# Seven block products in place of eight in the projections of forgetting attention

### What is the reference?

```python
def odd_layer(x, norm_g, w_in, b_forget, w_out):       # x: 512 x 2048
    hn = rmsnorm(x, norm_g)
    proj = hn @ w_in                                    # 2048 x (4*2048 + 16), f32
    q, k, v, z, f_logit = jnp.split(proj, cuts, axis=-1)
    log_f = jax.nn.log_sigmoid(f_logit + b_forget)
    o = forgetting_attention(q, k, v, log_f)            # 16 heads of 128, causal softmax
    o = o * jax.nn.silu(z)
    return x + o @ w_out
```

### Which lines change?

Heads 1 to 15 (units 0 to 14 compute them) take their four tiles as two pairs, (q, k) and (v, gate). A pair is a 2 x 2 block product: two halves of the inner dimension, two tiles of outputs, and two halves of 256 tokens. It is computed as seven products of blocks of 1024 x 128 with 256 columns, each with three matmuls for 128 of the inner dimension, so 168 matmuls of 256 columns stand for 96 of 512. The weight operands are blocks or differences of blocks, which VectorE forms in the raw buffers (T1 to T4, instructions of 1024 columns); ScalarE rounds seven operands for a pair, GpSimd makes six of the seven low parts and VectorE one (`l1`). The products' sums go through the two banks of a pair, with parts taken out by ScalarE (`x1`, `x5`, `x2`, `c21`) and VectorE (`c12`, `c22`, `c11`). The sums of activations are formed once, by the `fold_...` functions, before unit 0. The heads' results go to HBM (`mixed`) after each unit and come back before the output projection, as their place in the SBUF now holds folded activations. The raw weights have four buffers (four blocks of a pair) where there were two.

The core of the diff (removed lines, declarations and the last unit left out; the removed functions stand above):

```diff
+        w7_acts = ((half_k(act_hi[:, 0:HK, :], 0), half_k(act_lo[:, 0:HK, :], 0)),
+                   (s1_hi, s1_lo),
+                   (s2_hi, s2_lo),
+                   (s4_hi, s4_lo),
+                   (half_k(act_hi[:, 0:HK, :], 1), half_k(act_lo[:, 0:HK, :], 1)),
+                   (half_k(act_hi[:, HK:KT, :], 0), half_k(act_lo[:, HK:KT, :], 0)),
+                   (half_k(act_hi[:, HK:KT, :], 1), half_k(act_lo[:, HK:KT, :], 1)))
...
+        def fold_whole(dve, q):
+            t = fold_t[q]
+            if q == 0:
+                fold_dve.start(0)
+            for name, k, half in (("x11", 0, 0), ("x21", 0, 1), ("x22", 1, 1), ("x12", 1, 0)):
+                if q and name == "x22":
+                    fold_dve.wait(dve, "l10", 0)
+                if q and name == "x12":
+                    fold_pool.wait(dve, "l40", 0)
+                fold_dve.mark(nc.vector.tensor_tensor(t[name], part_of(act_hi, q, k, half).bitcast(F32),
+                                                      part_of(act_lo, q, k, half).bitcast(F32), ALU.add), f"{name}{q}")
+        def fold_sums(dve, q):
+            F, t = fold_dve, fold_t[q]
+            F.wait(dve, f"x12{q}", 0)
+            F.mark(nc.vector.tensor_tensor(t["x22"], t["x21"], t["x22"], ALU.add), f"s1{q}")
+            F.wait(dve, f"s1{q}", 0)
+            F.mark(nc.vector.tensor_tensor(t["x21"], t["x11"], t["x21"], ALU.subtract), f"s3{q}")
+            F.wait(dve, f"s3{q}", 0)
+            F.mark(nc.vector.tensor_tensor(t["x11"], t["x22"], t["x11"], ALU.subtract), f"s2{q}")
+            F.wait(dve, f"s2{q}", 0)
+            F.mark(nc.vector.tensor_tensor(t["x12"], t["x12"], t["x11"], ALU.subtract), f"s4{q}")
+            fold_act.wait(dve, f"h1{q}", 0)
+            F.mark(nc.vector.tensor_tensor(s1_lo[:, 4 * q:4 * q + 4, :], t["x22"],
+                                           s1_hi[:, 4 * q:4 * q + 4, :].bitcast(F32), ALU.subtract), f"l1{q}")
...
+        W7_ROLES = ({"11": 0, "21": 1, "12": 2, "22": 3}, {"11": 3, "21": 1, "12": 2, "22": 0})
+        W7_SOURCE = ("11", "11", "11", "22", "12", "21", "11")
+        W7_POOL = (0, 2, 3, 4, 5, 6)
+        x1, x5, x2 = (w7_x[:, j, :] for j in range(3))
...
+        def w7_sync(sp):
+            def fetch(p, role, pp):
+                n = p * 2 + (N_TILES + (role[1] == "2"))
+                h = int(role[0] == "2")
+                sp.dma_start(w7_buffer(pp, role).rearrange("p k c -> p (k c)"),
+                             stream[bass.ds(n, 1), h, :, :].rearrange("a p w -> (a p) w")).then_inc(w7_loaded[role], 16)
+            def pair(u, pp):
+                p = at_pair(u, pp)
+                if not first_pair(u, pp):
+                    w7_prep.wait(sp, "T3", p - 1)
+                    sp.wait_ge(w7_lo, p * 6 - 3)
+                fetch(p, "11", pp)
+                if not first_pair(u, pp):
+                    sp.wait_ge(w7_lo, p * 6 - 2)
+                fetch(p, "12", pp)
+                if not first_pair(u, pp):
+                    sp.wait_ge(w7_lo, p * 6)
+                fetch(p, "21", pp)
+                fetch(p, "22", pp)
...
+        def w7_product(pe, u, par, pp, i):
+            p = at_pair(u, pp)
+            b, d = w7_banks(pp)
+            dst = (b, d, b, d, b, d, b)[i]
+            slot = w7_slot(par, pp, i)
+            if i == 1:
+                w7_prep.wait(pe, "l1", p)
+            else:
+                pe.wait_ge(w7_lo, p * 6 + (W7_POOL.index(i) + 1))
+            if i == 0:
+                if first_pair(u, pp):
+                    pe.wait_ge(evac_act, N_ODD + 3 - ODD_SHIFT)
+                else:
+                    w7_out.wait(pe, "c11", p - 1)
+            elif i == 1:
+                if first_pair(u, pp):
+                    pe.wait_ge(evac_act, N_ODD + 4 - ODD_SHIFT)
+                    fold_dve.wait(pe, "l11", 0)
+                else:
+                    w7_part.wait(pe, "c21", p - 1)
+            else:
+                if i < 5:
+                    w7_part.wait(pe, ("x1", "x5", "x2")[i - 2], p)
+                else:
+                    w7_out.wait(pe, ("c12", "c22")[i - 5], p)
+                if first_pair(u, pp) and i < 4:
+                    fold_pool.wait(pe, ("l21", "l41")[i - 2], 0)
+                if first_pair(u, pp) and i == 4:
+                    fold_dve.wait(pe, "l31", 0)
+            hi, lo = w7_acts[i]
+            first = i in (0, 1, 5)
+            for j in range(HK):
+                pe.matmul(dst, w_hi[:, slot, j, :], hi[:, j, :], start=first and j == 0, stop=False,
+                          skip_group_check=True)
+                pe.matmul(dst, w_lo[:, slot, j, :], hi[:, j, :], start=False, stop=False, skip_group_check=True)
+                mm = pe.matmul(dst, w_hi[:, slot, j, :], lo[:, j, :], start=False, stop=j == HK - 1,
+                               skip_group_check=True)
+            mm.then_inc(w7_pe, 1)
+        def w7_cast(act, u, par, pp, i):
+            p = at_pair(u, pp)
+            if i in (0, 3, 5):
+                act.wait_ge(w7_loaded[W7_SOURCE[i]], p * 16 + 16)
+            else:
+                w7_prep.wait(act, {1: "T1", 2: "T2", 4: "T3", 6: "T4"}[i], p)
+            if first_pair(u, pp) and i < W7_RING:
+                act.wait_ge(pe_half, 2 * (N_ODD + 2) + i + 1)
+            else:
+                act.wait_ge(w7_pe, p * 7 + (i - 3))
+            nc.scalar.activation(w_hi[:, w7_slot(par, pp, i), :, :], w7_buffer(pp, W7_SOURCE[i]),
+                                 ACT.Copy).then_inc(w7_hi, 1)
+        def w7_part_out(act, u, pp, name):
+            p = at_pair(u, pp)
+            b, d = w7_banks(pp)
+            scale = 1.0 if pp else ODD_SCALE
+            if name == "x1":
+                w7_part.start(p)
+                act.wait_ge(w7_pe, p * 7 + 1)
+                w7_part.mark(nc.scalar.activation(x1, b, ACT.Copy, scale=scale), name)
+            elif name == "x5":
+                act.wait_ge(w7_pe, p * 7 + 2)
+                w7_part.mark(nc.scalar.activation(x5, d, ACT.Copy), name)
+            elif name == "x2":
+                act.wait_ge(w7_pe, p * 7 + 3)
+                w7_part.mark(nc.scalar.activation(x2, b, ACT.Copy), name)
+            else:
+                act.wait_ge(w7_pe, p * 7 + 7)
+                w7_part.mark(nc.scalar.activation((at_q_in, at_v_in)[pp][:, HT:T], b, ACT.Copy, scale=scale), name)
+                w7_part.finish()
+        def w7_sum_out(dve, u, pp, name):
+            p = at_pair(u, pp)
+            b, d = w7_banks(pp)
+            second = (at_k_in, at_gate)[pp]
+            if name == "c12":
+                w7_out.start(p)
+                if pp:
+                    dve.wait_ge(mixed_stored, u * 16 + 16)
+                w7_part.wait(dve, "x2", p)
+                dve.wait_ge(w7_pe, p * 7 + 4)
+                w7_out.mark(nc.vector.tensor_tensor(second[:, 0:HT], d, x2, ALU.add), name)
+            elif name == "c22":
+                dve.wait_ge(w7_pe, p * 7 + 5)
+                w7_out.mark(nc.vector.tensor_tensor(second[:, HT:T], b, x5, ALU.add), name)
+            else:
+                dve.wait_ge(w7_pe, p * 7 + 6)
+                w7_out.mark(nc.vector.scalar_tensor_tensor(
+                    out=(at_q_in, at_v_in)[pp][:, 0:HT], in0=d, scalar=1.0 if pp else ODD_SCALE, in1=x1,
+                    op0=ALU.mult, op1=ALU.add), name)
+                w7_out.finish()
+        def w7_vector(dve, u, par, pp, name):
+            p, K, tt = at_pair(u, pp), w7_prep, nc.vector.tensor_tensor
+            b11, b21, b12, b22 = (w7_buffer(pp, r) for r in ("11", "21", "12", "22"))
+            if name == "T1":
+                K.start(p)
+                dve.wait_ge(w7_lo, p * 6 + 1)
+                dve.wait_ge(w7_loaded["12"], p * 16 + 16)
+                K.mark(tt(b11, b12, b11, ALU.subtract), name)
+            elif name == "T2":
+                K.wait(dve, "l1", p)
+                dve.wait_ge(w7_loaded["22"], p * 16 + 16)
+                K.mark(tt(b11, b22, b11, ALU.subtract), name)
+            elif name == "T3":
+                K.mark(tt(b12, b22, b12, ALU.subtract), name)
+            elif name == "T4":
+                dve.wait_ge(w7_lo, p * 6 + 2)
+                dve.wait_ge(w7_loaded["21"], p * 16 + 16)
+                K.mark(tt(b11, b21, b11, ALU.subtract), name)
+                K.finish()
+            else:
+                slot = w7_slot(par, pp, 1)
+                dve.wait_ge(w7_hi, p * 7 + 2)
+                K.mark(tt(w_lo[:, slot, :, :], b11, w_hi[:, slot, :, :].bitcast(F32), ALU.subtract), name)
+        def w7_gpsimd(pool):
+            def unit(u, par):
+                for pp in range(2):
+                    for i in W7_POOL:
+                        slot = w7_slot(par, pp, i)
+                        pool.wait_ge(w7_hi, at_pair(u, pp) * 7 + (i + 1))
+                        for k0 in (0, HK // 2):
+                            part = slice(k0, k0 + HK // 2)
+                            last = nc.gpsimd.tensor_tensor(w_lo[:, slot, part, :],
```

(204 more changed lines are left out.)

350 lines of the change are left out of this document (232 added, 118 removed).

### Where does the old version spend its time?

How to read it: one execution, slowest core, us unless ns; L and a number is a source line. 1 busy time by engine, 2 the same in 40 slices (tenths; PEclk the granted TensorE clock), 3 DMA queues, 4 the chain that set the end, 5 groups by cost and what they waited for, 6 DMA issues and landing times.

```text
span 2983.8 us, 47371 instructions
## 1 busy us (share of the span) xinstructions
PE 2930.7 (98%) x18318; PEld 2361.9 (79%) x18318; DVE 1230.7 (41%) x1811; ACT 1185.7 (40%) x1604; POOL 1275.3 (43%) x973
## 2 busy tenths in 40 slices
PE   8999999999999999999999999999999999999998
PEld 6777777777777887777787777887888888888887
DVE  7565555334434128777823343123222222222312
ACT  6433444255655223333334563234333233333422
POOL 1223332433334546766643334444444444444543
PEclk9999999999999999999999999999999999999999
DMA  5111111322223443233342233433322232322343
GB/s 217 59 59 59 58 53 58 92 80 78 70 71 97 156 127 103 88 100 99 95 141 85 92 106 121 148 119 100 95 91 92 88 91 89 97 88 91 96 127 115
DMA packets 94390, 290.17 MB, mean 97 GB/s; under 512 B 10288, under 2 KB 16560, under 8 KB 93248
## 3 DMA queue, kind: packets, MB, share of 16 engines
q1 hardware_dynamic: 69440, 242.19, 26.1%
q10 hardware_dynamic: 24832, 46.28, 4.7%
HBM read 269.52 MB, written 18.91 MB: 97 GB/s over the span
## 4 chain that ended last, share of the span: by engine, by line
PE 82%; DVE 9%; issue 5%; POOL 2%; ACT 1%; DMA 1%; DVEq 0%; ACTq 0%; POOLq 0%; SPq 0%
PE ps L366 16%; PE ps L368 16%; PE ps L367 16%; PE ps L1056 4%; PE ps L1057 4%; PE ps L1058 4%; PE ps L1376 3%; PE ps L1378 2%; PE ps L1377 2%; DVE arena L2798 1%; POOL w_lo L2939 1%; PE ps L1441 1%; PE ps L1108 1%; PE ps L1921 1%; PE ps L1938 1%
## 5 line engine op out<-in xcount | busy, mean ns | idle before, releaser
L2939 POOL TENSOR_TENSOR w_lo<-raw,w_hi 128x512 fp32r<-128x512 f32 x872 | 1156.9, 1349 | 1655.5 <-ACT w_hi L789 1654.4
L366 PE MATMUL ps<-act_hi,w_hi 128*128 128x512 f32 x2192 | 860.7, 393 | 9.8 <-POOL w_lo L2939 4.4
L368 PE MATMUL ps<-act_lo,w_hi 128*128 128x512 f32 x2192 | 853.9, 390 | 0.0
L367 PE MATMUL ps<-act_hi,w_lo 128*128 128x512 f32 x2192 | 853.3, 389 | 0.0
L789 ACT ACTIVATE w_hi<-raw 128x1024 fp32r<-128x1024 f32 x440 | 464.2, 1055 | 582.0 <-PE ps L368 350.2
L366 PEld LDWEIGHTS ps<-act_hi,w_hi 128*128 128x128 f32 x2192 | 411.5, 188 | 107.6 <-issue 14.7
L368 PEld LDWEIGHTS ps<-act_lo,w_hi 128*128 128x128 f32 x2192 | 411.4, 188 | 86.3
L367 PEld LDWEIGHTS ps<-act_hi,w_lo 128*128 128x128 f32 x2192 | 411.7, 188 | 84.3 <-issue 0.7
L1056 PE MATMUL ps<-act_hi,w_hi 128*128 128x512 f32 x736 | 294.4, 400 | 0.0
L1057 PE MATMUL ps<-act_hi,w_lo 128*128 128x512 f32 x736 | 287.0, 390 | 0.0
L1058 PE MATMUL ps<-act_lo,w_hi 128*128 128x512 f32 x736 | 286.7, 390 | 0.0
(11 more groups left out here) (439 smaller groups left out, 3530.8 us busy)
## 6 DMA issues: line engine op xcount, KB each, us to landing
raw<-stream SPq DMA_DIRECT2D x440, 512.0 KB, 3.5
residual<-mix ACTq DMA_DIRECT2D x32, 256.0 KB, 2.1
arena<-residual ACTq DMA_DIRECT2D x32, 256.0 KB, 2.7
arena<-x_rows SPq DMA_DIRECT2D x4, 1024.0 KB, 18.2
arena<-x ACTq DMA_DIRECT2D x16, 256.0 KB, 2.9
kept_qk<-mix ACTq DMA_DIRECT2D x16, 256.0 KB, 2.3
arena<-kept_qk ACTq DMA_DIRECT2D x16, 256.0 KB, 3.7
arena<-decays ACTq DMA_DIRECT2D x16, 256.0 KB, 3.1
```

The lines of the kernel that those rows point to most:

```text
L366: pe.matmul(dst, w_hi[:, slot, j, :], act_hi[:, a, :], start=first, stop=False)
L367: pe.matmul(dst, w_lo[:, slot, j, :], act_hi[:, a, :], start=False, stop=False)
L368: mm = pe.matmul(dst, w_hi[:, slot, j, :], act_lo[:, a, :], start=False, stop=last)
L2939: last = nc.gpsimd.tensor_tensor(w_lo[:, s, part, :], raw[:, s % 2, part, :], w_hi[:, s, part, :].bitcast(F32), ALU.subtract)
```

### What were the times without the change?

| | before |
|---|---|
| median of 3 timed runs | 2986.66 us (2986.6 to 2988.08) |
| span of the profiled execution, which is its own time on the profiler's clock | 2983.8 us |
| TensorE busy, whole span | 2930.7 us (98%) |
| VectorE, ScalarE, GpSimd busy, whole span | 1230.7, 1185.7, 1275.3 us |
| the 16 heads' score matmuls (line 1921), first and last start | 2051.8 and 2787.7 us |
| stretch 2100.80 to 2787.70 (14 units, 686.90 us): TensorE busy | 686.90 us |
| the same: VectorE, ScalarE, GpSimd busy | 165.76, 239.51, 287.70 us |
| the same: granted TensorE clock, share of the DMA engines | 1.00, 0.30 |
| casts `w_hi` in it (ScalarE, 1024 columns) | 112, mean 1056 ns |
| transfer of a weight half of 512 KB, from issue to landing | median 3.5 us |

### What happened to the run time?

New time over old: 1.0263, so slower.

The kernel after takes 3064.75 us (median of 4 runs, 3063.64 to 3067.09), the kernel before 2986.63 us (4 runs): a ratio of 1.0263, 95% interval 1.0248 to 1.0277. It is 78 us slower. The prediction was 2960 us, 2934 to 2992 us.

A forecast was written before the change was run, and what follows sets the result against it. The prediction took TensorE to bound the odd layer's units; 53 us saved on matmuls, less 20 us of waits and 7 us at the ends, gave 26 us saved and 2960 us, range 2934 to 2992 us.

The forecast's parts named there:

- 53 us saved on matmuls: Odd layer's 15 units: projections go from 43.6 to 40.1 us, so a unit falls by 3.5 us to 45.5 us.
- 20 us of waits in the units: TensorE's waits in 15 units, 1.3 us each, from VectorE and GpSimd overlap, chains through ScalarE, loads and four weight slots.
- 7 us at both ends: Before and after the units: forming the folded activations and reloading the heads' results cost about 7 us more.
- 46.6 us against 45.5 us: Per unit: VectorE's and GpSimd's work, run wholly one after the other, fills about 46.6 us, more than the unit's 45.5 us.
- The rival: In the units, VectorE's and GpSimd's subtractions wait for each other: 49.5 us a unit, about 3000 us; chance of slower 0.17.

### Why was the prediction wrong?

It forecast 2960 us from three terms: 53 us saved on matmuls, 20 us of waits in the units, 7 us at both ends. Measured, as differences of the profiled executions:

| term | forecast | measured |
|---|---|---|
| matmuls of 15 units | -53 us | about -44 us |
| waits in the units, and the clock that falls behind them | +20 us | about +85 us |
| both ends of the stage | +7 us | +39.5 us |
| sum | -26 us | +80.3 us |

**The matmuls: nearly right.** The prediction priced a matmul of 256 columns at 0.1193 us; in the new units it costs 0.120 us. With GpSimd's subtractions cut to an eighth of their columns a unit took 46.78 us, 0.65 us of it waits, so TensorE's own work is 46.1 us, where it was 49.06 us. That gives (49.06 - 46.1) x 15 = 44 us, 9 us less than forecast. Most of the expected saving exists; it is lost elsewhere.

**The waits in the units: the step that failed, and the main cause of the slowdown.** A unit of the kernel after takes 51.78 us, 5.65 us more than TensorE's own work, 85 us in 15 units, where the prediction had 1.3 us a unit. Of these TensorE waits 58.4 / 15 = 3.9 us before the transposes of the softmax weights, and what is left, about 1.8 us, goes with the work at half clock behind these waits (an estimate by difference; mean granted clock of the units 0.96, 1.00 before). It waits because VectorE's four scalings of the softmax weights meet GpSimd's subtractions and take 4.3 to 5.5 us in 14 of the 15 units, in place of 1.27 us; in the first unit they fell into a pause of GpSimd, took 1.28 us, and TensorE waited 0.65 us. Two runs with all work kept show it. With the four scalings moved to ScalarE the wait fell to 0.7 us, the mean granted clock in the units was 1.00 again, and the kernel took 2998.52 us in place of 3064.75 us; with GpSimd merely held back until the scalings were done it took 3010.94 us. So about 66 us hang on four short instructions of a unit; what is left of the 85 us in the run with the scalings on ScalarE is mostly the short waits of 0.7 us a unit before the transposes and 0.3 us for low parts.

The prediction had seen that the two engines slow each other, from a subtraction that took 1.659 us beside GpSimd and 0.693 us alone. It then added up busy time, 46.6 us against 45.5 us, and spread the excess over the unit as 1.3 us. That is the wrong sum: the casts and splits of q and k are slow beside GpSimd too (1458 and 1665 ns), and cost TensorE nothing; in a run where VectorE formed its weight differences for 128 columns only, they were still that slow, and a unit took 46.73 us. What counts here is whether an instruction that TensorE waits for meets GpSimd. Before the change GpSimd was idle when the scalings ran (in one unit from 2104.8 to 2109.6 us, the scalings at 2108.3 us); afterwards it works through a backlog just then (in one unit without a pause from 2443.0 us on, the scalings at 2452.3 us). The prediction did not look up where GpSimd stands at that moment, priced only the differences and splits and not the scalings, and left out the clock.

**The rival was right in direction.** The strongest way to the other side named the two engines' subtractions waiting for each other, with 49.5 us a unit and 3000 us. The engines were right, the place (scalings, not subtractions) and the size (51.78 us) were not.

**The ends: the term was mis-sized.** They cost 39.5 us, not 7 us: nearly all of the 44 us saved, so that without the waits in the units the kernel would only be level with the one before (2989.88 us with GpSimd's work cut, 2986.25 us before). The first scores come 26.5 us later. TensorE has nothing else to do for 17.2 us while VectorE and GpSimd finish the folded activations; VectorE splits the first head's k behind them, and also behind the first weight difference and its low part (T1 and `l1` of the first pair). Before that T1 VectorE stands idle 4.72 us, until GpSimd, itself just done with the folding, has made its first low part of a weight. Moving ScalarE's casts ahead of the folding took one wait of 8.0 us away and lengthened the next from 17.2 to 26.6 us; the time stayed at 3063.24 us. No kernel with less folding was measured, so the share of the folding's work and that of its order are not separated. The end is 13.0 us longer, with one wait of 9.6 us for the first matmul of the output projection. The trace shows it beside late weights: ScalarE's casts there waited 4.72 and 1.53 us for weight transfers, which were queued around the reload of the heads' results, and the matmul started at 2865.66 us. That was only read from the trace, not tested.

```profile
2861.94 1.06 ACT L761 ACTIVATE w_hi<-raw 128x1024 fp32r<-128x1024 f32 x1 [4.72 <-DMA raw<-stream]
```

### What carries over to other kernels?

When two engines disturb each other, don't add up their busy times: take the chain that the bounding engine waits for, and ask for each instruction in it what the other engine does at that moment, before and after the change. A change that fills a helper engine's pauses can slow a short instruction which it never touches; here it paid to move that instruction to an engine that isn't disturbed. And a stage that becomes shorter by a little in every unit must first pay for its set-up: here 44 us of matmuls against 39.5 us at both ends.

### What did the runs show of the hardware that was not expected?

- VectorE's in-place scaling of f32 in the SBUF took 383 ns on average in the kernel before and 1293 ns beside GpSimd's two-input subtraction, and the cast of 512 columns 414 ns (the cast of k in the kernel before) and 1458 ns. The loss was about 1 us whether a scaling had 256 or 512 columns: 128 columns went from 287 to 899 ns, 256 from 348 to 1377, 384 from 415 to 1417, 512 from 481 to 1480. GpSimd lost little by the scalings: 5.31 us for four subtractions, where two alone take 2.54 us.
- ScalarE's scaling of the same tiles took 551 ns beside the same subtractions, and so was quicker there than VectorE's.
- Of TensorE's 14 waits of 3.4 to 4.7 us in the units, 13 were followed by some microseconds at half clock; in the runs without these waits the mean was 1.00. By difference, an estimate, the waits of 3.9 us a unit thus cost about 5.7 us.
- A stream of matmuls of 256 columns, each with its own f32 weights whose loading lasts 188 to 192 ns, went at 0.120 us each: the loads did not hold the matmuls to their own duration.
